# Convolution taps, the state-space prologue and the sums of squares in a two-layer HGRN2 and Mamba-2 decoder step

### What does this kernel compute?

```python
u = xn @ w_in
q, fr, iv, go, z, xbc, dt = jnp.split(u, PROJ_SPLITS, axis=-1)
...
o_hg, s_hg_new = _gla_chunked(q, k, v, g_log, s_hg.astype(f32))
o_hg = _rmsnorm(o_hg, hg_norm_w.reshape(HG_HEADS, HG_VDIM)) * jax.nn.silu(go...)
xbc_c, s_conv_new = _causal_conv(xbc, s_conv, conv_w, conv_b)
xbc_c = jax.nn.silu(xbc_c).astype(f32)
...
y, s_ssm_new = _ssd_chunked(xs, dt, dt * A, Bh, Ch, s_ssm.astype(f32))
y = y + d_skip.astype(f32)[:, None] * xs
y = y.reshape(Bsz, L, M_DINNER) * jax.nn.silu(z.astype(f32))
y = _rmsnorm(y.reshape(Bsz, L, M_GROUPS, M_DINNER // M_GROUPS), ...)
o = jnp.concatenate([o_hg, y], axis=-1).astype(xn.dtype) @ w_out
```

### What was edited?

1. `hgrn`, TensorE: the third V turn stands behind the first scores; the three K turns write banks 0, 1, 2, and the third waits for nothing.
2. `HALVES`: the two halves of unit 7 stand in two places, so that in group 0 one of them lies between the two broadcasts of `RTO`.
3. Taps: `ACC` becomes three buffers (`ACC0` in place, `ACC1` and `ACC2` over `APR` and what follows it). The older taps of quarter 0 stand behind the loop of heads; the newest taps of quarters 1 and 2 stand on ScalarE right behind the inverse root of group 1; the older taps of quarters 1 and 2 follow on VectorE ahead of the splits.
4. `mamba`: the small products stand between gate units 1 and 2, the `CS` transposes and the first running-sum broadcast between 2 and 3. ScalarE's exponentials, copies and SiLUs are put in that order. `CS` is made by GpSimd earlier and `CO` stored earlier; the load of the third state buffer `SIN2` waits for the first SiLU in place of the `CS` transposes.
5. Table loads: one is placed ahead of the last head, one ahead of the softplus (two loads become one), one behind the pairs.
6. Statistics: VectorE adds the squares of four channel tiles to one (four additions), TensorE then needs 4 matmuls in place of 16. Sqrt and VectorE's reciprocal become Ln and Exp on ScalarE.

```diff
-          ((6, 0),), ((6, 1),), ((7, 0), (7, 1)))
+          ((6, 0),), ((6, 1),), ((7, 0),), ((7, 1),))
...
-            sp.wait_ge(csturn_ready.sem, csturn_ready.after(l, 1))
+            sp.wait_ge(xc_ready.sem, xc_ready.after(l, 2))
             ssm_state_in(l, 2)
...
             for h in range(HG):
                 beside(9 + h)
+                if h == 3:
+                    nc.scalar.preload_act_table_set("natural_log_exp_and_others")
...
             nc.scalar.activation(RTO[:], RTO[:], ACT.Exp, scale=-0.5).then_inc(orinv_ready.sem, 1)
+            if g == 1:
+                newest_tap(l, 1)
+                newest_tap(l, 2)
             beside(13)
...
             act.wait_ge(ohl_ready.sem, ohl_ready.after(l, 2))
+            conv_silu(l, 0)
             gate(l, 1)
-            newest_tap(l, 1)
-            conv_silu(l, 0)
-            gate(l, 2)
-            newest_tap(l, 2)
-            conv_silu(l, 1)
-            gate(l, 3)
             act.wait_ge(remp_ready.sem, remp_ready.after(l, 1))
...
+            conv_silu(l, 1)
+            gate(l, 2)
+            conv_silu(l, 2)
+            copy(CO[:].rearrange("p (b c) -> p b c", b=3), PS[0:27, 0:3, :]).then_inc(co_ready.sem, 1)
+            gate(l, 3)
             decays(0)
-            conv_silu(l, 2)
...
-                nc.scalar.activation(SQS[:, 0:2, t:t + n], PS[:, b:8:4, T:T + n], ACT.Sqrt, bias=EPST[:], scale=2.0 / D
+                nc.scalar.activation(SQS[:, 0:2, t:t + n], PS[:, b:8:4, T:T + n], ACT.Ln, bias=EPST[:], scale=2.0 / D
+            nc.scalar.activation(SQS[:, 0:2], SQS[:, 0:2], ACT.Exp, scale=-0.5).then_inc(srinv_ready.sem, 1)
...
                 beside(9 + h)
-                if g == 1 and h < 3:
-                    older_tap(l, 0, h)
             if g == 0:
                 decays(l, 1)
+            else:
+                for j in range(3):
+                    older_tap(l, 0, j)
...
+            for g in range(2):
+                dve.wait_ge(sqs_ready.sem, sqs_ready.after(l, g + 1))
+                s = SQS[:, 4 * g:4 * g + 2]
+                V.tensor_tensor(s, s, SQS[:, 4 * g + 2:4 * g + 4], ALU.add).then_inc(sqssum_ready.sem, 1)
+            for g in range(2):
+                V.tensor_tensor(SQS[:, 4 * g], SQS[:, 4 * g], SQS[:, 4 * g + 1], ALU.add).then_inc(sqssum_ready.sem, 1)
...
-            V.reciprocal(SQS[:, 0:2], SQS[:, 0:2]).then_inc(srinv_ready.sem, 1)
...
             scores(l, g, 0)
+            pe.wait_ge(vtok_ready.sem, vtok_ready.after(l, g * 3 + 1))
+            turn(PROJ[g][3][:], TURNS[2], 4, vturn_ready)
...
             for j, n in enumerate(TURNS):
-                if j == 2:
-                    pe.wait_ge(ktok_ready.sem, ktok_ready.after(l, g * 3 + 1))
-                turn(W[:, 1], n, j % 2, kturn_ready)
+                turn(W[:, 1], n, j, kturn_ready)
...
-            beside(14)
+                beside(14 + j)
```

More of the change, by code:

```diff
@@ L874, in hgrn @@
             copy(HH[:, 4 * g:4 * g + 4, :], SQO[:]).then_inc(ohh_ready.sem, 1)
-            beside(14)
+            beside(15)
             if g == 0:
@@ L1364, in mamba @@
         def mamba(l):
-            split_lo(l, ahead(unit(U_IN + 23)))
             for q in (1, 2):
@@ L1726, in hgrn @@
                 q.then_inc(obc_ready.sem, 1)
-            beside(14)
+                beside(14 + j)
         def mamba(l):
-            for j in range(1, 4):
-                b = 6 - 2 * (j % 2)
-                if j == 1:
-                    pe.wait_ge(gor_ready.sem, gor_ready.after(l, 4))
-                else:
-                    pe.wait_ge(z_ready.sem, z_ready.after(l, j - 1))
-                by_columns(l, unit(U_IN + 22 + j), (b, b + 1))
+            pe.wait_ge(gor_ready.sem, gor_ready.after(l, 4))
+            by_columns(l, unit(U_IN + 23), (4, 5))
             pe.wait_ge(ohg_ready.sem, ohg_ready.after(l, 8))
@@ L1799, in mamba @@
             pe.wait_ge(btok_ready.sem, btok_ready.after(l, 3))
-            pe.wait_ge(cs_ready.sem, cs_ready.after(l, 2))
-            for c in range(CT):
-                q = pe.transpose(PS[0:27, 5 + c // 4, (c % 4) * P:(c % 4 + 1) * P], CS[:, c, :], IDENT[:])
-            q.then_inc(csturn_ready.sem, 1)
-            pe.wait_ge(co_ready.sem, co_ready.after(l, 1))
             pe.wait_ge(wx_ready.sem, wx_ready.after(l, 3))
```

93 lines of the change are left out of this document (56 added, 37 removed).

### What does the profiler show before the change?

One profiled execution on the slowest core, in us unless ns is written; L12 is line 12 of the kernel. 1 busy time (PEld: TensorE's weight loads), 2 busy tenths in 40 slices (PEclk: granted clock), 3 DMA queues, 4 the chain that ended last, 5 costly groups with the idle time before them and its releaser, 6 DMA issues.

```text
span 1949.4 us, 28997 instructions
## 1 busy us (share of the span) xinstructions
PE 1814.7 (93%) x12352; PEld 1709.0 (88%) x12352; DVE 1020.9 (52%) x1179; ACT 774.9 (40%) x900; POOL 245.6 (13%) x147
## 2 busy tenths in 40 slices
PE   7999989899987999999999999899998889899998
PEld 6999979887875789999989999798787758899997
DVE  5454344656556555543354443456575666544433
ACT  5444235222235445443344433432312554444423
POOL 0111000031113200110001110000302041011100
PEclk9999989999988999999999999899998989999998
DMA  4444424433343443444434444252433433344442
GB/s 143 147 151 151 151 89 130 119 114 119 93 133 109 141 130 108 151 151 151 150 105 145 147 145 151 76 176 65 125 108 114 131 116 114 109 151 151 151 151 70
DMA packets 237467, 250.12 MB, mean 128 GB/s; under 512 B 6920, under 2 KB 221648, under 8 KB 237382
## 3 DMA queue, kind: packets, MB, share of 16 engines
q1 hardware_dynamic: 199264, 230.18, 37.3%
q10 hardware_dynamic: 38118, 18.72, 3.5%
HBM read 228.36 MB, written 20.52 MB: 128 GB/s over the span
## 4 chain that ended last, share of the span: by engine, by line
PE 86%; ACT 5%; DVE 4%; DMA 1%; issue 1%; POOL 1%; ACTq 0%; SPq 0%; DVEq 0%; POOLq 0%
PE PS L1481 25%; PE PS L1482 24%; PE PS L1483 24%; PE PS L1586 4%; ACT WH L638 2%; PE PS L1502 1%; PE PS L1705 1%; DMA ssm_sample<-SIN 1%; PE PS L1556 1%; PE PS L1823 1%; DVE MS L1141 1%; DVE ACC L1234 0%; PE PS L1786 0%; PE PS L1613 0%; PE PS L1694 0%
## 5 line engine op out<-in xcount | busy, mean ns | idle before, releaser
L1016 DVE TENSOR_TENSOR WL<-RAW,WH 128x2048 fp32r<-128x2048 f32 x200 | 471.6, 2358 | 532.7 <-ACT WH L638 532.6
L1481 PE MATMUL PS<-XH,WH 128*128 128x320 f32 x2240 | 713.4, 318 | 22.2 <-DVE XL L1111 7.8
L638 ACT ACTIVATE WH<-RAW 128x2048 fp32r<-128x2048 f32 x200 | 382.7, 1914 | 852.4 <-PE PS L1483 831.8
L1482 PE MATMUL PS<-XL,WH 128*128 128x320 f32 x2240 | 701.0, 313 | 0.0
L1483 PE MATMUL PS<-XH,WL 128*128 128x320 f32 x2240 | 700.9, 313 | 0.0
L1481 PEld LDWEIGHTS PS<-XH,WH 128*128 128x128 f32 x2240 | 429.8, 192 | 45.6 <-issue 19.2
L1482 PEld LDWEIGHTS PS<-XL,WH 128*128 128x128 f32 x2240 | 429.2, 192 | 1.7 <-issue 0.8
L1483 PEld LDWEIGHTS PS<-XH,WL 128*128 128x128 f32 x2240 | 428.6, 191 | 0.0
L1481 PE MATMUL PS<-HH,WH 128*128 (+1 forms) x960 | 297.4, 310 | 7.4 <-DVE HF L1175 3.9
L1483 PE MATMUL PS<-HH,WL 128*128 (+1 forms) x960 | 296.6, 309 | 0.0
L1482 PE MATMUL PS<-HL,WH 128*128 (+1 forms) x960 | 296.6, 309 | 0.0
(11 more groups left out here) (274 smaller groups left out, 1561.1 us busy)
## 6 DMA issues: line engine op xcount, KB each, us to landing
RAW<-w_in SPq DMA_DIRECT2D x52, 1024.0 KB, 5.3
RAW<-ffn_w_gate SPq DMA_DIRECT2D x44, 1024.0 KB, 5.3
RAW<-ffn_w_up SPq DMA_DIRECT2D x44, 1024.0 KB, 5.3
RAW<-ffn_w_down SPq DMA_DIRECT2D x44, 1024.0 KB, 4.9
RAW<-w_out SPq DMA_DIRECT2D x16, 1024.0 KB, 4.9
SIN<-state_ssm SPq DMA_DIRECT2D x16, 512.0 KB, 4.1
ssm_sample<-SIN SPq DMA_DIRECT2D x16, 512.0 KB, 4.1
SIN<-state_hgrn ACTq DMA_DIRECT2D x12, 512.0 KB, 4.4
```

What stands on the lines that cost most here:

```text
L638: return nc.scalar.activation(out, in_, ACT.Copy, scale=scale)
L1016: V.tensor_tensor(WL[:, slot, :], RAW[:, slot, :], WH[:, slot, :].bitcast(F32), ALU.subtract).then_inc(lo_ready.sem, 1)
L1481: pe.matmul(out, wh, hi, start=first, stop=False)
L1482: pe.matmul(out, wh, lo, start=False, stop=False)
```

### What were the times without the change?

| what | value |
|---|---|
| three runs | 1950.45, 1950.9 and 1948.14 us, median 1950.45 |
| the profiled execution | 1951.21 us, of which the span is 1949.4 |
| mean granted TensorE clock, as a share of 2.4 GHz | 0.964 |
| TensorE busy | 1814.7 us, 93% |
| VectorE, ScalarE, GpSimd busy | 52%, 40%, 13% |
| DMA | 128 GB/s over the span |
| mixer of layer 0, from V's turns to the last statistic | 343 to 684 us |
| the same in layer 1 | 1302 to 1643 us |

### Faster or slower?

New time over old: 0.9749, so faster.

The changed kernel took 1901.66 us in the median of its runs beside 1949.34 for the kernel before: 0.9749 of its time, 95% interval 0.9734 to 0.9764. The forecast was 1903, with a range of 1887 to 1919. The other three show the same time and the same mean clock, 0.955 to 0.956 beside 0.973 to 0.978.

A forecast was written before the change was run, and what follows sets the result against it. TensorE, busy for 93% of the span, was taken as the bound, with waits and low-clock time to win. Terms summed to -23.5 us a layer, -47.0 in two, so 1950.45 became 1903; range 1887 to 1919.

The forecast's parts named there:

- V turns, K turns, heads: Mixer's head groups: removed waits and the low clock behind them win 10.8, 4.1 and 7.7 us a layer.
- K turns' term: K turns in three banks: the third waits no more; -1.2 in group 0, -2.9 in group 1, -4.1 us a layer.
- heads' term: Taps behind group 1's heads: without the YT wait and clock fall they take 27.0, not 34.7; -7.7 us a layer.
- Second broadcast between the halves: Unit 7, head group 0: broadcast comes later (+1.1), clock falls behind a 3.0 us wait (+2.0); +3.1 us a layer.
- rival A: Clock falls behind the 3.0 wait, narrow products and last wait; one removed fall stays: 7.3 us a layer, 1918, chance 20%.
- Narrow products: Gate unit 2, right behind the small products: half speed for 3.3 us, +1.7 us a layer.
- Prologue, transposes, table load: From gate unit 1 into the first pair: -1.5 reordering, -0.5 transposes, -1.0 table load, us a layer.
- Last squares: Statistics: fewer matmuls and less waiting -2.3, possible clock fall in the new 2.0 us wait +1.0; -1.3 us a layer.
- C: Rival: V turns and heads wait for ScalarE to empty banks, half their 18.5 us lost; -14.3 a layer, 1922, chance 8%.
- B: Rival: clock falls at none of the new places, gate unit 1 and transposes gain; -31.4 us a layer, 1888, chance 12%.
- D: Rival: TensorE stays at 1.2 GHz from the narrow products through the eight pairs; +36 us a layer, 1975, chance 4%.

The follow-up runs named there:

- second profile: Profile of an execution of the changed kernel without the long stretch at 1.2 GHz; its own time 1905.09 us, span 1903.3.
- one block: Changed kernel with both broadcasts of the inverse root next to each other, both halves of unit 7 behind them: 0.973 of before, median 1896.8 us.
- old prologue: Kernel before with everything of the change but the new order of gate units, small products and transposes and what goes with it: 0.9755, median 1902.5 us.
- BMK first: Changed kernel, but GpSimd fills CM ahead of WX, makes BMK right behind the third WX, and WXB last: 0.9696 of before, median 1891.0 us.
- first profile: Profile of an execution of the changed kernel with TensorE at 1.2 GHz through all eight pairs of layer 0; such executions took 1932 to 1934 us.
- Z first: Changed kernel, but behind gate unit 3 ScalarE empties its banks into Z before making a later unit's high part: 0.9934 of before, median 1951.5 us.

### Why the prediction held, and where it didn't

The total, 1903 against 1901.7, is better than its terms. The mixer won 50.1 us in the second profile where 47.0 were forecast, and its terms were off by up to 4.8 a layer, in both directions.

**V turns, K turns, heads.** -10.8, -4.1 and -7.7 a layer were forecast, -11.0, -3.5 and -7.7 measured by place; undoing V and taps cost 23 and 17 us where 21.6 and 14.8 were expected. The step that carried these was to read the price of a wait as its length and the lower clock behind it, from the earlier trace rows, and to compare the same loop in the two head groups. The K turns' term was 0.6 too large, about half of that by a reading: the half unit behind the turn of group 0 had started at 407.53 and not at the turn's printed end, 407.78, since neighbouring matmuls overlap in the timeline. What the heads' term left out is the 1.5 in gate unit 1: the 0.50 over 3.1 us at its start in the earlier trace rows goes with the heads' waits, and I had left it standing at 8.7.

**Second broadcast between the halves.** +3.1 forecast, +2.6 by place, 5 for 6.2 when undone. The edit cost time, as the forecast said, and rival A's condition was met here: clock 0.54 in the half unit behind the wait. Over all profiles with that wait the fall came in 13 of 16 layers (14.0 us for the row of the table, 12.5 where it did not come), with one block in 3 of 8.

**Narrow products.** The forecast put a fall (+1.7) in gate unit 2 because of the earlier trace rows, 293.0 to 296.3. In the changed kernel that unit runs at 1.00 in all four layers, and over the twelve profiles with the new prologue the fall came there once in 24 layers: with the V turns back, layer 1, where it cost 1.5.

```profile
1517.80:1521.80 4.00, 4.00 (x18) 0.57 0.00 0
```

Yet the place that the forecast took it from is no coincidence. Behind or inside that group of 48 matmuls of 16 columns (some 4.4 us at full clock, with no wait in front) the clock fell in both layers of all fourteen profiles. The group in `mamba` that stands ahead of gate unit 2 has fewer, not all of them so narrow, and takes 3.2 us (558.87 to 562.04). So the reading was right for its place; the step that failed was to carry it to a shorter and mixed group. No run tells what in the two groups makes the difference.

**Prologue, transposes, table load.** This is the step that failed, and the sum hid it. Forecast -1.5, -0.5 and -1.0; by place -4.4, -2.3 and +3.8, which looks like -2.9, near the -3.0. But the experiment with the old prologue gives the same time, so its worth is 0: of the -4.4, 1.5 are the heads' (above), and the rest is given back in the pairs. I had priced each fall of the clock where it stood and never asked where the fall in front of the XC transposes would move once the work there was packed. It had been nearly free, over waits; now it lies on the pairs, whose term was -1.0 and measured +3.8. Nor is the 0 the prologue's last word: with BMK first the same prologue stands at 1891.0, 11.5 under the old one's 1902.5. The old prologue with BMK first was not run; its wait for BMK was 0.2, so there was little for that order to win. The wait for BMK (2.6) was missed too: GpSimd's chain WX, WXB, CM, BMK was named as what ends that stretch, but not costed in the new order, in which less of TensorE's work covers it. The table load in the first pair is not to be seen: pairs and two units take 59.1 with it (the old prologue) and 59.9 without it ("BMK first", layer 1), where waits of 0.6 for WXB, 0.3 and 0.2 for two states stand in place of 0.8 and 0.2. The load now stands on the chain ahead of DEC instead.

**Last squares.** -2.3 of matmuls and waits forecast, -2.5 measured and 4.7 in all when undone. The +1.0 for a fall of the clock behind the wait was half right (where it comes it costs 1.5, the 1.9 us of work that 3.4 us at that level hold against 3.4): none in layer 0 of the second profile, one in layer 1, beginning 1.3 us behind the wait:

```profile
1596.70:1598.00 1.30, 1.30 (x9) 0.99 0.00 0
1598.00:1601.40 3.40, 3.40 (x15) 0.50 0.59 189
```

**The rivals.** C did not happen: the heads of group 1 take the 27.2 of group 0. B did not either, A in one of its four places and in one layer of two at another, the last wait. D was forecast at 4% and by a fall "from the narrow products on", in both layers; the place was wrong and the kind was right. Its price per layer, +36, lies near what was measured by luck: D spread it over 80 us of work, of which 45% was to double, but the pairs alone, 45 us of it, take 82% longer. In the first profile the clock fell in front of the pairs of layer 0 and did not come back in them:

```profile
591.48:601.59 10.11, 10.11 (x55) 0.51 0.17 50
601.59:671.50 69.91, 69.22 (x371) 0.50 0.34 98
673.50:680.50 7.00, 7.00 (x50) 1.00 0.00 0
```

A pair takes 10.2 in place of 5.6, TensorE pauses for 0.7 us in 70, and the level is back 3 us into w_out's dense units (they begin at 670.53). That cost 31 us in each of the four executions where it happened (1932 to 1934 beside 1898 to 1905). The Trainium skill, TensorE: Matmul & The Clock Gate, section Seeing it yourself, tells of a clock stuck low for over 50 us, at a quarter of the full one. This trace shows 82 us at 0.50, so a longer stretch at another level, and the time of a pair bears it out. It should have had a larger chance than 4%: the prediction knew the pairs to be the one long stretch without dense matmuls, and knew of a fall in front of them, and did not join the two.

What stays open: why the low clock in front of the pairs ends after some 10 us in most executions and not at all in others. The same code did both in one execution, in its two layers. How far the wait for BMK alone causes the long stretch is open as well: one block without BMK first had none in five executions.

### What carries over to other kernels?

When waits are taken out of a stretch, ask where the clock's fall will lie afterwards: over a wait it is nearly free, over packed work it costs a little under half of each microsecond (from the first state update to the second 10.1 us in place of 5.6 here). A stage of small matmuls behind a dense one should be entered without a pause: 2.6 us of GpSimd's order were worth 11 us of the total, and the 20 executions of the four kernels that have that order, without "Z first", show none of the long stretches at 1.2 GHz. And an instruction that is moved later takes with it whatever waits for it in every queue: a low part moved by one pair held back a fetch, the fetch two loads, and that cost 30 us and more in the median.

### What did the runs show of the hardware?

- Once TensorE was at 1.2 GHz inside the eight pairs (short groups of matmuls of 64 or 128 columns, with one group of 512 and one of 320 in most pairs; busy 69.2 of 69.9 us), it stayed there for 55 to 82 us in six layers of four profiled executions. In four of these layers it was back 3 to 6 us into the dense matmuls of w_out, in two it was back 1.7 and 1.9 us ahead of them. In other layers it came back inside that stage after 7 to 14 us.
- A wait of 3.0 us was followed by a fall in 13 of 16 layers (window 0.54), one of 1.7 in the same place in none of two, and waits of 1.0 and 0.7 there in 3 of 8. So the length of the last wait weighs, but does not decide alone.
- Without any wait, the clock fell inside or within 1 us behind 48 matmuls of 16 columns (some 4.4 us at full clock) in all 28 layers of the fourteen profiles; behind a mixed group of 16 to 128 columns that takes 3.2 us it fell in one layer of 24.
- A one-column activation of SiLU, placed where ScalarE is idle, moves the table load of 1.28 us off the path (11.05 us at the place in place of 14.0, 1.3 of it the load); the next SiLU then follows without one.
